# A hybrid DeltaNet and attention layer on eight cores: the front's order of modulation sums and norm changed, attention's steps moved by a slot

### Which function is being tuned?

```python
mod = jnp.dot(jax.nn.silu(c), w_ada) + b_ada
shift1, scale1, gate1, shift2, scale2, gate2 = jnp.split(mod[:, None, :], 6, axis=-1)
h = rms_norm(x, norm1_w) * (1.0 + scale1) + shift1
proj = jnp.dot(h, w_in)
qkv_dn, z_dn, beta_dn, a_dn, q_sw, kv_sw, gates = split_last(proj, IN_SIZES)
y_dn = deltanet_branch(qkv_dn, z_dn, beta_dn, a_dn, conv_w, dn_a_log, dn_dt_bias, dn_out_norm_w)
y_sw = window_gqa_branch(q_sw, kv_sw, q_norm_w, k_norm_w, sink)
gate_dn, gate_sw = jnp.split(jax.nn.sigmoid(gates), 2, axis=-1)
x = x + gate1 * jnp.dot(gate_dn * jnp.dot(y_dn, w_dn_proj) + gate_sw * jnp.dot(y_sw, w_swa_proj), w_out)
h = rms_norm(x, norm2_w) * (1.0 + scale2) + shift2
x = x + gate2 * jnp.dot(jnp.square(jax.nn.relu(jnp.dot(h, w_mlp_in))), w_mlp_out)
```

### What was edited?

The front's groups become four of four sections. The sums of both modulation sections are taken row by row in turn, in one sum per section instead of an even and an odd one, so a group needs half as many products with ones. The first tiles of group g+1 are summed before group g's results are read. VectorE now multiplies x by gain and rstd in one instruction, ScalarE adds the shift while it makes the high part, and GpSimd has no part in it. The tiles' order in the stream follows. Convolutions 2 to 6 come some weight tiles later. Attention's turning of probabilities and its product with v come a slot of one DeltaNet tile later each; later modulation tiles are placed differently between the weight tiles. In the DeltaNet units two scalings of the end states move ahead of a weight split. The diff, cut to its core:

```diff
-FRONT_K = ((0, 4), (4, 4), (8, 4), (12, 2), (14, 2))
+FRONT_K = ((0, 4), (4, 4), (8, 4), (12, 4))
...
-ADA_AFTER[W_SWQ - 1] = 1
-ADA_AFTER.update({W_SWQ + n: 1 for n in (1, 2, 3, 5, 7)})
-ADA_AFTER.update({W_DN + 2 + n: 1 + (n + 1) % 2 for n in range(N_REST - 2)})
-ADA_AFTER[W_GATE + 1] = 3
-
-
-FRONT_ADA = [(g, section, t) for g, (_, n) in enumerate(FRONT_K) for section in (1, 0) for t in range(n)]
+ADA_AFTER.update({W_SWKV + n: 1 + n // 3 for n in range(4)})
+ADA_AFTER.update({W_SWQ + n: 1 for n in (3, 7)})
+ADA_AFTER.update({W_DN + n: 1 + (n % 3 == 0) * (n < 11) for n in range(2, N_REST)})
+ADA_AFTER.update({W_Z + n: 1 for n in (0, 2, 4, 6)})
+ADA_AFTER[W_GATE + 1] = N_ADA - 2 * KT - sum(ADA_AFTER.values())
+assert 0 < ADA_AFTER[W_GATE + 1] < 4
+
+
+FRONT_PAIRS = 4
+FRONT_ROWS = KT // FRONT_PAIRS
+FRONT_ADA = [(g, section, t) for g in range(len(FRONT_K)) for t in range(FRONT_PAIRS) for section in (1, 0)]
 FRONT_STEPS = 2 * KT
 assert len(FRONT_ADA) == 2 * KT
 
 
...
+    plan = []
+    ada = [0]
+
+    def modulation(many):
+        for _ in range(many):
+            plan.append(("ada", ada[0]))
+            ada[0] += 1
+
+    modulation(2 * FRONT_PAIRS)
+    for g in range(len(FRONT_K)):
+        more = 2 if g + 1 < len(FRONT_K) else 0
+        modulation(more)
+        plan.append(("w", 2 * g))
+        modulation(more)
+        plan.append(("w", 2 * g + 1))
+        modulation(2 * more)
     for w in range(W_SWKV, N_W):
         plan.append(("w", w))
-        for _ in range(ADA_AFTER.get(w, 0)):
-            plan.append(("ada", ada))
-            ada += 1
-    assert ada == N_ADA
+        modulation(ADA_AFTER.get(w, 0))
+    assert ada[0] == N_ADA
...
-        pool.wait_ge(rstd_done, 1)
-        for k in range(KT):
-            pool.tensor_tensor(xs[:, k, :], xs[:, k, :], rstd[:, :], ALU.mult).then_inc(x_scaled, 1)
...
-        for g, (k0, many) in enumerate(FRONT_K):
-            act.wait_ge(gain_done, g + 1)
-            for k in range(k0, k0 + many):
-                act.wait_ge(x_scaled, k + 1)
-                if k >= 4:
-                    act.wait_ge(lo_made, k - 3)
-                act.activation(scaled[k % 4][:, :], xs[:, k, :], ACT.Identity, bias=mod[:, SH1 + k:SH1 + k + 1], scale=gain[:, 0, k:k + 1]).then_inc(scaled_done, 1)
-                act.wait_ge(scaled_done, k + 1)
-                act.activation(act_hi[:, k, :], scaled[k % 4][:, :], ACT.Copy).then_inc(hi_made, 1)
-                split_hi_piece(k)
+        for k in range(KT):
+            split_hi_piece(k)
+            act.wait_ge(scaled_done, k + 1)
+            act.activation(act_hi[:, k, :], scaled[k % 4][:, :], ACT.Identity, bias=mod[:, SH1 + k:SH1 + k + 1]).then_inc(hi_made, 1)
 
...
+        def ada_pair(g, t):
+
+            if g >= 2 and t == 0:
                 dve.wait_ge(ada_summed, g - 1)
-            for m in range(rows):
-                row = t * rows + m
-                acc, src = front_sum(g, section, row % 2), raw[buffer(pos)][:, m * cols:(m + 1) * cols]
-                if row < 2:
-                    dve.tensor_scalar(acc, src, csilu[:, row:row + 1], None, ALU.mult).then_inc(ada_chain, 1)
-                else:
-                    dve.wait_ge(ada_chain, steps[0] - 1)
-                    dve.scalar_tensor_tensor(out=acc, in0=src, scalar=csilu[:, row:row + 1], in1=acc, op0=ALU.mult, op1=ALU.add).then_inc(ada_chain, 1)
-                steps[0] += 1
+            for m in range(FRONT_ROWS):
+                row = t * FRONT_ROWS + m
+                for section in (1, 0):
+                    pos = POS_ADA[2 * FRONT_PAIRS * g + 2 * t + 1 - section]
+                    if m == 0:
+                        dve.wait_ge(raw_full[buffer(pos)], landed(pos))
+                    acc, src = front_sum(g, section), raw[buffer(pos)][:, m * 4 * P:(m + 1) * 4 * P]
+                    if row == 0:
+                        dve.tensor_scalar(acc, src, csilu[:, row:row + 1], None, ALU.mult).then_inc(ada_chain, 1)
+                    else:
+                        dve.wait_ge(ada_chain, steps[0] - 1)
+                        dve.scalar_tensor_tensor(out=acc, in0=src, scalar=csilu[:, row:row + 1], in1=acc, op0=ALU.mult, op1=ALU.add).then_inc(ada_chain, 1)
+                    steps[0] += 1
 
...
+        def normed(k):
+
+            for j in range(2):
+                dve.scalar_tensor_tensor(out=scaled[(k + j) % 4][:, :], in0=xs[:, k + j, :], scalar=gain[:, 0, k + j:k + j + 1], in1=rstd[:, :], op0=ALU.mult, op1=ALU.mult).then_inc(scaled_done, 1)
+            for j in range(2):
+                split_lo_piece(k + j)
+                dve.wait_ge(hi_made, k + j + 1)
+                dve.scalar_tensor_tensor(out=act_lo[:, k + j, :], in0=scaled[(k + j) % 4][:, :], scalar=mod[:, SH1 + k + j:SH1 + k + j + 1], in1=act_hi[:, k + j, :].bitcast(FP32), op0=ALU.add, op1=ALU.subtract).then_inc(lo_made, 1)
+
+        for t in range(FRONT_PAIRS):
+            ada_pair(0, t)
+        dve.wait_ge(rstd_done, 1)
         for g, (k0, many) in enumerate(FRONT_K):
+            following = g + 1 < len(FRONT_K)
+            if following:
+                ada_pair(g + 1, 0)
             front_finish(g)
-            following = tile + 2 * FRONT_K[g + 1][1] if g + 1 < len(FRONT_K) else tile
-            for k in range(k0, k0 + many):
-                dve.wait_ge(hi_made, k + 1)
-                dve.tensor_tensor(act_lo[:, k, :], scaled[k % 4][:, :], act_hi[:, k, :].bitcast(FP32), ALU.subtract).then_inc(lo_made, 1)
-                split_lo_piece(k)
-                if tile < following:
-                    ada_front(tile)
-                    tile += 1
-            while tile < following:
-                ada_front(tile)
-                tile += 1
+            normed(k0)
+            if following:
+                ada_pair(g + 1, 1)
+            normed(k0 + 2)
+            if following:
+                ada_pair(g + 1, 2)
+                ada_pair(g + 1, 3)
...
         convolve(0, W_SWKV + 1)
         stream_to(W_SWKV + 1)
         convolve(1, W_SWKV + 2)
-        convolve(2, W_SWKV + 2)
         stream_to(W_SWKV + 2)
-        convolve(3, W_SWKV + 3)
+        convolve(2, W_SWKV + 3)
         stream_to(W_SWKV + 3)
 
...
-        convolve(4, W_SWQ)
         stream_to(W_SWQ)
-        convolve(5, W_SWQ + 1)
+        convolve(3, W_SWQ + 1)
         stream_to(W_SWQ + 1)
-        convolve(6, W_SWQ + 2)
+        convolve(4, W_SWQ + 2)
+        stream_to(W_SWQ + 5)
+        convolve(5, W_SWQ + 6)
+        stream_to(W_SWQ + 7)
+        convolve(6, W_DN)
...
-                    for odd in range(2):
-                        last = pe.matmul(bank[7][:, at:at + 1], part(front_sum(g, section, odd), j), ones[:, 0:1], start=odd == 0, stop=odd == 1)
+                    last = pe.matmul(bank[7][:, at:at + 1], part(front_sum(g, section), j), ones[:, 0:1], start=True, stop=True)
...
         front_ada_sum(0)
         for g, (k0, many) in enumerate(FRONT_K[:-1]):
             for k in range(k0, k0 + many):
-                if k == k0 + many - 1:
-                    front_ada_sum(g + 1)
                 pe.wait_ge(lo_made, k + 1)
                 pe.wait_ge(lo_done, k + 1)
                 for n in range(N_FRONT):
                     end = front_product(k, n, k == 0, False)
                 end.then_inc(piece_used, 1)
+            front_ada_sum(g + 1)
+        for k in range(KT - 4, KT - 2):
+            pe.wait_ge(lo_made, k + 1)
+            pe.wait_ge(lo_done, k + 1)
+            for n in range(N_FRONT):
+                end = front_product(k, n, False, False)
+            end.then_inc(piece_used, 1)
         pe.wait_ge(lo_made, KT)
         pe.wait_ge(lo_done, KT)
...
         def scores(h):
             pe.wait_ge(qk_copied, 2)
             if h:
-                pe.wait_ge(p_dve, 6 * (h - 1) + 1)
+                pe.wait_ge(p_dve, 6 * h)
             pe.matmul(bank[4][:, 0:3 * P], q_t[:, h, :], k_t[:, h * KV_HEADS // HEADS, :], start=True, stop=True).then_inc(scores_mm, 1)
...
-            if i >= 2:
+            if i >= 2 and i % 2 == 0:
                 h = (i - 2) // 2
-                if i % 2 == 0:
-                    if h:
-                        attend(h - 1)
-                    scores(h)
-                else:
-                    turn_probabilities(h)
+                if h:
+                    turn_probabilities(h - 1)
+                scores(h)
+            elif i >= 5:
+                attend((i - 5) // 2)
```

More of the change, by code:

```diff
@@ L220, in hybrid_block_kernel @@
     small_t = nc.alloc_sbuf_tensor_at("small_t", [P, BLOCKS, P], FP32, offset=small_at)
-    front_acc = [nc.alloc_sbuf_tensor_at(f"front_acc{b}", [P, 2, 2, 4 * P], FP32, offset=acc_at + b * size_of([P, SLOT])) for b in range(2)]
+    front_acc = [nc.alloc_sbuf_tensor_at(f"front_acc{b}", [P, 2, 4 * P], FP32, offset=acc_at + b * size_of([P, PIECE])) for b in range(2)]
     prob_t = nc.alloc_sbuf_tensor_at("prob_t", [P, 3 * P], FP32, offset=after_act + 2 * HEADS * P * 4)
@@ L318, in hybrid_block_kernel @@
```

(83 more changed lines are left out.)

25 lines of the change are left out of this document (5 added, 20 removed).

### Where does the old version spend its time?

One profiled execution on the slowest core, in us unless ns is written; L12 is line 12 of the kernel. 1 busy time (PEld: TensorE's weight loads), 2 busy tenths in 40 slices (PEclk: granted clock), 3 DMA queues, 4 the chain that ended last, 5 costly groups with the idle time before them and its releaser, 6 DMA issues.

```text
span 1389.5 us, 15155 instructions; the slowest of 8 cores (1368.9 to 1389.5 us)
## 1 busy us (share of the span) xinstructions
PE 1139.6 (82%) x5734; PEld 937.6 (67%) x5734; DVE 998.2 (72%) x1281; ACT 714.8 (51%) x1024; POOL 218.6 (16%) x280
## 2 busy tenths in 40 slices
PE   5157478989688787869888888798999799999996
PEld 3146366758577676669777687696877577777774
DVE  2856455678765766686687686787887788888885
ACT  4022123456443435744545554555766677777774
POOL 1700001311121212033043161150000000000000
PEclk9577688989897798899999999999999899999999
DMA  9645856485744664954724535246999699999992
GB/s 286 202 145 194 265 178 228 151 310 197 287 165 161 225 256 144 331 194 147 263 91 182 186 121 228 107 152 242 321 345 359 242 317 344 337 341 341 337 364 118
DMA packets 71064, 326.72 MB, mean 235 GB/s; under 512 B 5696, under 2 KB 21056, under 8 KB 38480
## 3 DMA queue, kind: packets, MB, share of 16 engines
q1 hardware_dynamic: 66976, 310.91, 64.3%
q0 software_dynamic: 4016, 14.85, 3.2%
HBM read 320.50 MB, written 5.24 MB: 234 GB/s over the span
## 4 chain that ended last, share of the span: by engine, by line
PE 45%; DVE 25%; DMA 12%; issue 8%; ACT 7%; POOL 2%; SPq 1%; DVEq 0%; ACTq 0%; POOLq 0%
PE bank L1536 11%; PE bank L1537 10%; PE bank L1538 10%; DVE w_lo L1065 8%; DMA raw<-in_adastream_dram 6%; ACT w_hi L632 4%; DMA raw<-in_wstream_dram 4%; DVE front_acc L1118 4%; DVE ada_acc L1039 2%; PE bank L1592 2%; PE bank L1839 2%; PE bank L1845 2%; DVE conv L1160 2%; DMA raw_late<-in_wstream_dram 1%; DVE ada_acc L1053 1%
## 5 line engine op out<-in xcount | busy, mean ns | idle before, releaser
L1065 DVE TENSOR_TENSOR w_lo<-raw,w_hi 128x1024 fp32r<-128x1024 f32 x270 | 326.4, 1237 | 63.2 <-ACT w_hi L632 60.7
L632 ACT ACTIVATE w_hi<-raw 128x1024 fp32r<-128x1024 f32 x270 | 276.6, 1054 | 83.5 <-PE bank L1538 49.8
L1536 PE MATMUL bank<-w_hi,h_hi 128*128 128x512 f32 x416 | 184.0, 442 | 23.8 <-DVE w_lo L1065 16.7
L1537 PE MATMUL bank<-w_hi,h_lo 128*128 128x512 f32 x416 | 171.4, 412 | 0.0
L1538 PE MATMUL bank<-w_lo,h_hi 128*128 128x512 f32 x416 | 170.5, 410 | 0.0
L1536 PE MATMUL bank<-act_hi,w_hi 128*128 128x512 f32 (+1 forms) x384 | 150.1, 391 | 4.3 <-DVE w_lo L1062 4.1
L1537 PE MATMUL bank<-act_hi,w_lo 128*128 128x512 f32 (+1 forms) x384 | 146.2, 381 | 0.0
L1538 PE MATMUL bank<-act_lo,w_hi 128*128 128x512 f32 (+1 forms) x384 | 145.4, 379 | 0.0
L604 POOL TENSOR_TENSOR a_lvl<-amat,joins 128x384 f32<-128x384 f32 (+1 forms) x72 | 108.1, 1520 | 158.4 <-DVE amat L1358 101.5
L1118 DVE SCALAR_TENSOR_TENSOR front_acc<-raw,csilu,front_acc 128x512 f32<-128x512 f32 (+1 forms) x140 | 94.8, 744 | 32.2 <-DMA raw<-in_adastream_dram 32.0
L1536 PEld LDWEIGHTS bank<-w_hi,h_hi 128*128 128x128 f32 x416 | 83.0, 199 | 49.0 <-DVE w_lo L1065 24.5
(11 more groups left out here) (321 smaller groups left out, 2236.2 us busy)
## 6 DMA issues: line engine op xcount, KB each, us to landing
raw<-in_wstream_dram SPq DMA_DIRECT2D x121, 1024.0 KB, 8.0
raw<-in_adastream_dram SPq DMA_DIRECT2D x80, 1024.0 KB, 6.4
raw_acc<-in_wstream_dram SPq DMA_DIRECT2D x22, 1024.0 KB, 15.8
raw_late<-in_wstream_dram SPq DMA_DIRECT2D x22, 1024.0 KB, 17.2
raw<-in_mostream_dram SPq DMA_DIRECT2D x14, 1024.0 KB, 13.9
raw_acc<-in_mostream_dram SPq DMA_DIRECT2D x10, 1024.0 KB, 14.9
raw<-in_adalast_dram SPq DMA_DIRECT2D x8, 1024.0 KB, 5.5
raw_late<-in_mostream_dram SPq DMA_DIRECT2D x8, 1024.0 KB, 13.0
```

What stands on the lines that cost most here:

```text
L632: act.activation(w_hi[q % 4][:, :], raw[buffer(pos)][:, half * PIECE:(half + 1) * PIECE], ACT.Copy).then_inc(hi_done, 1)
L1065: dve.tensor_tensor(w_lo[q % 4][:, :], raw[buffer(POS_W[w])][:, half * PIECE:(half + 1) * PIECE], w_hi[q % 4][:, :].bitcast(FP32), ALU.sub ...
L1536: pe.matmul(out, a_hi, b_hi, start=first, stop=False)
L1537: pe.matmul(out, a_lo, b_hi, start=False, stop=False)
```

### How fast was the old version?

| | before |
|---|---|
| time, median of 2 runs | 1400.66 us (1397.5 to 1403.82) |
| time of the profiled execution | 1391.29 us |
| its span on the slowest core | 1389.5 us |
| TensorE busy | 1139.6 us (82%) |
| VectorE busy | 998.2 us (72%) |
| ScalarE busy | 714.8 us (51%) |
| GpSimd busy | 218.6 us (16%) |
| moved by DMA | 326.72 MB, mean 235 GB/s |
| granted TensorE clock, mean | 0.898 of full speed |

### What was expected?

The prediction took the front to be bound by VectorE's modulation sums and their transfers, and attention by TensorE's waits for VectorE's probabilities: 1400.7 - 40 - 25 is 1335 us, between 1312 and 1366 us.

### Faster or slower?

Run time went down by 5.7%.

| | before | after |
|---|---|---|
| time, median | 1399.23 us (10 runs) | 1318.96 us (11 runs) |
| ratio of the times | 1 | 0.943, 95% interval 0.939 to 0.946 |
| span of the profiled execution | 1389.5 us | 1315.3 us |
| TensorE busy | 1139.6 us (82%) | 1114.0 us (85%) |
| VectorE busy | 998.2 us (72%) | 991.2 us (75%) |

The kernel became 5.7% faster, 80 us of 1399. Executions in which one die ran at a lower clock are among the medians' runs and are left out of the ratios; an effect of a run is therefore worked out from ratios, times 1399.2 us.

What follows compares the result with a forecast made beforehand.

Steps and rivals of the forecast that it cites:

- The front: Before projection products run freely: last sum near 165 us, 55 us sooner, about 15 us given back, net about 40 us.
- The way to the other side: Transfers hold the front's groups at some 47 us and VectorE, with scaling added, takes back attention's gain, leaving 1390 us.
- GpSimd beside VectorE: In the front: scaling off GpSimd ends VectorE's 1.46 us steps; first group's sums complete near 54 us, 10 us sooner.
- VectorE's standing in the front: VectorE's waits, 7.00 us for a four-section group's products with ones and others for transfers, would be mostly covered.
- Its example for the transfers: In the front, VectorE was said to stand still for transfers 10.85 us ahead of a group's last tile.
- Attention: In the attention stage, turning probabilities a slot later saves about 25 of TensorE's 43.4 us of waits for them.
- VectorE's load: In the attention stage, said to keep the rest of TensorE's 43.4 us of waits beyond the 25 us saved.
- What lies behind: The stages behind front and attention should simply start sooner; no gain of their own in the sum.

Runs made afterwards that it cites:

- the front with the places: The changed kernel with attention's steps put back to their old slots; measured 1365.00 us, ratio 0.978 to the kernel before.

### Why was the prediction right, and where its sizes were off?

The prediction of 1335 us, with a range of 1312 to 1366, held the time, 1318.96 us; the gain was 80 us where 65 were forecast. The main cause of the outcome is two parts, nearly equal and nearly independent: with the front's part alone the kernel took a share of 0.968 of its old time (44 us less), with attention's steps alone one slot later 0.973 (37 us less), and the product of the two is the whole change's 0.943.

- **The front, forecast 40 us, measured 44.** The prediction had the first group's sums complete near 54 us, then 36 us for each later group, so the last sums near 165 us, 55 us sooner, and took off 15 us for the last group, which has four instead of two sections behind its sums. In the mean of the cores the first group's products with ones began at 53.9 us, a later group lasted 36.2 us, and the last products began at 162.6 us instead of 214.3, so 51.7 us sooner. From there to the first copy of a projected tile out of its bank it took 20.4 us instead of 12.4. The first size was 3 us too large and the second, which counts the other way, 7 us too large, so the front ended 43.7 us sooner; that its term came out within 4 us is in part luck. The way to the other side, by which the transfers would hold a group at its old pace of 47 us, did not come about: VectorE's work between the first and the last products stayed at 91 to 93 us, while its idle time there fell from 64.8 to 20.1 us.
- **GpSimd beside VectorE, forecast 10 us, measured 10 to 13.** The prediction found the cause in 8 steps of VectorE that took 11.65 us beside GpSimd, and called that 1.46 us each. They are two short steps and six long ones: beside GpSimd a step comes every 1.70 us, one for each of its multiplications, and alone every 0.67 us. The change brought the first group's products forward by 9.7 us in the mean of the cores, from 63.6 to 53.9 us. With GpSimd's 16 multiplications put back into the changed kernel, with their results unused, they came 11.8 us later, the front ended 12.8 us later and the kernel was 14 us slower (about 4 to 25).
- **VectorE's standing in the front.** The prediction named the wait for the products with ones and the transfers, without saying how they hang together. Its example for the transfers, 10.85 us ahead of a group's last tile, is a piece of the chain in which VectorE was at work for all but 3.2 us. Runs took the two apart in part. With the wait of 27.6 us put back into the changed kernel, by reading the results first and making each product twice, the front ended 12.6 us later. With both weight tiles ahead of the next group's modulation tiles again, and the results read first but each product made once, the front ended 21.2 us later and a group lasted 43.1 us instead of 36.2. So the order of tiles in a ring of four buffers counts for much, and is likely the larger part: VectorE's wait for the products grew by 23.9 us in the first of these two kernels and only by 11.0 us in the second, and yet the second lost more. A weight tile that waits for the norm held back all transfers behind it; the transfer queue waited 83.4 us for such tiles before and 21.5 us after, and the share of the DMA engines between the first and the last products was 0.65 before and 0.88 after. The three costs, 12.8 + 12.6 + 21.2, make 46.6 us beside the 51.7 us by which the last products came sooner. They overlap, and no kernel had all three put back at once, so this is no exact account.
- **Attention, forecast 25 us, measured 37: the term that was mis-sized.** The prediction took 43.4 us of TensorE's waits for the probabilities and kept 18 of them for "VectorE's load". With attention's steps alone a slot later, no such wait was left, and 10.7 us of another stood in their place. So the step that kept part of the wait for VectorE's load had no ground. VectorE had the room: from 345 to 555 us of the kernel before it was busy for 137.8 of 210 us, and 52.4 us of its own idle time was for the scores from TensorE, of which 22.1 us were left with the slots moved. Each engine waited for the other, since the steps from scores to turned probabilities had only one DeltaNet tile's time between them. The clock goes with it: in the changed kernel's stretch the granted clock was 0.93 instead of 0.84 and TensorE's busy time 5 us shorter.
- **The places of convolutions and modulation tiles** had no term in the sum, and are worth nothing on balance beside the new slots. With the old slots they cost 13 us: the front with the places took 1365.0 us, the front alone 1350.9 us (by their ratios 13 us apart, the intervals leaving about 5 to 21). The stretch between the last convolution and z's second half is 8.7 us longer after the change; with the slots alone it was 31.9 us against 34.3 before. The modulation tiles put there account for it: the stretch moves some 3.4 MB more at the same 330 GB/s, with a DMA share of 0.99.
- **What lies behind** simply started sooner, as forecast: from the first gates to the output it took 729.0 us before and 727.3 us after. The DeltaNet units alone took 311.9 to 314.5 us in the five of the kernels run that have the end states' scalings and the modulation tiles in their new places, and 315.4 to 317.8 us in the three that have neither, so some 3 us may lie there.

Not tried: the front and the slots together without the new places. That the places are worth about nothing there is worked out from the product of two ratios, whose intervals leave room for some 8 us either way, and from the stages, which differ by 1 us in all. How the convolutions, the modulation tiles and the end states' scalings share in the 13 us beside the old slots is open too.

### What carries over to other kernels?

When two engines wait for each other in turn and both have idle time in that stretch, the whole of the named wait may be the gain, as it nearly was here (37 of 43 us); look for it first in the number of slots between a step and its consumer. In a ring that is filled in order, ask of each tile what releases it: a tile that waits for a late result stops every transfer behind it, and putting two such tiles a few places forward again cost 21 us of the front here (part of it for results read first), more than the 13 us of the wait for results that was easier to see. Work moved to an "idle" engine is free only if the trace shows the neighbour's instructions at their old length beside it. And a mean over merged steps can hide two paces: ask for the steps beside the other engine by themselves.

### What did the runs show of the hardware?

- A VectorE multiply-add of 128x512 float32 from two SBUF operands comes every 0.67 us alone (10 in 6.70 us). While GpSimd multiplied tiles of 128x528 float32 it came every 1.70 us (15 in 25.60 us), one for each GpSimd instruction, in the changed kernel with those multiplications put back.
- A delay of that sort at the head of a chain with the transfers in it was not caught up: 12 us at 54 us became 13 us at 183 us and 14 us in the time.
- TensorE's products with ones, 128x128 by 128x1, took 3.57 us for 16 and 6.98 us for 32 in the kernel before, in all its groups, which is at a granted clock of 0.50, so at 1.2 GHz, after TensorE had stood for VectorE's sums. In the changed kernel some groups met the clock at its upper level, and 16 products took 1.95 us (core 0 at 87.2 us, granted clock 1.00).
